# Seven products for eight in the up projections of two SwiGLU halves, on eight cores

**Profile.** The page is one execution under the profiler, slowest core; times in us unless marked ns, Lnnn a source line. Parts: engine busy times, 40 slices in busy tenths (PEclk is TensorE's granted clock), DMA queues, the critical chain, the costliest instruction groups (busy, mean ns, idle before and its releaser), DMA issues.

```text
span 2838.2 us, 43288 instructions; the slowest of 8 cores (2826.9 to 2838.2 us)
## 1 busy us (share of the span) xinstructions
PE 2752.7 (97%) x17658; PEld 1674.5 (59%) x17658; DVE 934.6 (33%) x1383; ACT 358.9 (13%) x685; POOL 172.1 (6%) x227
## 2 busy tenths in 40 slices
PE   3999999999999999999999999899999999999998
PEld 1555555555555555655566666566666666666665
DVE  1333313322332235356711111243223333223333
ACT  2200000000000004433311111120000000000000
POOL 0000000000000000022211111000000000000000
PEclk9999999999999999999999999999999999999999
DMA  8543344334334328343374433544444433443323
GB/s 209 101 79 64 56 75 71 57 67 75 60 57 78 60 38 146 99 79 60 68 127 73 84 67 67 151 85 80 89 75 75 75 67 68 90 73 70 62 42 121
DMA packets 49288, 229.94 MB, mean 81 GB/s; under 512 B 4200, under 2 KB 17272, under 8 KB 34104
## 3 DMA queue, kind: packets, MB, share of 16 engines
q0 software_dynamic: 29744, 188.49, 38.6%
q1 hardware_dynamic: 18488, 38.58, 4.8%
q10 hardware_dynamic: 864, 0.11, 0.0%
HBM read 398.01 MB, written 18.39 MB: 147 GB/s over the span
## 4 chain that ended last, share of the span: by engine, by line
PE 93%; DMA 3%; DVE 2%; issue 1%; ACT 1%; ACTq 0%; DVEq 0%; SPq 0%
PE ps L277 45%; PE ps L295 23%; PE ps L500 8%; PE ps L399 5%; PE ps L507 4%; PE ps L523 3%; PE ps L343 3%; DMA stT<-sconv 2%; DMA RM<-xsp 1%; DVE RM L756 1%; PE ps L364 1%; DVE RM L738 1%; PE ps L255 0%; PE ps L425 0%; ACT RM L564 0%
## 5 line engine op out<-in xcount | busy, mean ns | idle before, releaser
L277 PE MATMUL ps<-RM 128*128 128x390 bf16 (+3 forms) x8256 | 1297.3, 320 | 16.5 <-DVE RM L738 15.0
L277 PEld LDWEIGHTS ps<-RM 128*128 128x128 bf16 x8256 | 805.6, 98 | 504.7 <-issue 26.0
L295 PE MATMUL ps<-RM 128*128 128x390 bf16 (+3 forms) x4128 | 684.7, 318 | 10.0 <-DVE RM L756 7.8
L756 DVE SCALAR_TENSOR_TENSOR RM<-ps,RM 128x780 f32<-128x780 f32 (+3 forms) x528 | 487.8, 924 | 213.8 <-PE ps L295 213.4
L295 PEld LDWEIGHTS ps<-RM 128*128 128x128 bf16 x4128 | 370.0, 97 | 318.5 <-issue 129.7
L747 DVE TENSOR_TENSOR RM<-RM,ps 128x390 bf16<-128x390 f32 (+3 forms) x258 | 138.6, 538 | 1109.5 <-PE ps L277 1098.9
L582 ACT ACTIVATE RM<-ps 128x390 f32<-128x390 f32 (+3 forms) x258 | 123.4, 478 | 1767.0 <-PE ps L277 1767.0
L500 PE MATMUL ps<-RM 128*128 128x346 bf16 (+1 forms) x1536 | 233.6, 310 | 2.4 <-DVE RM L874 2.4
L500 PEld LDWEIGHTS ps<-RM 128*128 128x128 bf16 x1536 | 150.1, 98 | 78.2 <-issue 2.8
L399 PE MATMUL ps<-RM 128*128 128x346 bf16 (+1 forms) x1152 | 176.7, 312 | 0.2 <-DVE RM L874 0.2
L399 PEld LDWEIGHTS ps<-RM 128*128 128x128 bf16 x1152 | 109.7, 98 | 69.3 <-issue 14.3
(11 more groups left out here) (96 smaller groups left out, 612.2 us busy)
## 6 DMA issues: line engine op xcount, KB each, us to landing
RM<-w_up POOLq DMA_DIRECT2D x86, 1024.0 KB, 9.7
RM<-w_dn POOLq DMA_DIRECT2D x20, 2048.0 KB, 16.5
RM<-w_gate POOLq DMA_DIRECT2D x16, 1536.0 KB, 13.4
RM<-w_conv POOLq DMA_DIRECT2D x8, 1536.0 KB, 12.9
RM<-w_o POOLq DMA_DIRECT2D x4, 2048.0 KB, 25.1
RM<-x SPq DMA_DIRECT2D x8, 780.0 KB, 35.8
RM<-xsp SPq DMA_DIRECT2D x8, 692.0 KB, 12.7
y<-RM SPq DMA_DIRECT2D x16, 346.0 KB, 3.3
```

The lines of the kernel that those rows point to most:

```text
L277: ins = e.q.matmul(bank(bks[part], n=n), lhsT=W[:, part, k, :], rhs=HID[fi][:, k, o:o + n], start=(k == 0), stop=(k == 15))
L295: ins = e.q.matmul(bank(b0 + j, n=n), lhsT=W[:, cl, (2 * i + j) * 128:(2 * i + j + 1) * 128], rhs=ACTO[fi][:, cl, o:o + n], start=(cl == 0 ...
L756: e.q.scalar_tensor_tensor(out=xs, in0=two(4 + 2 * (d % 2), n), scalar=0.5, in1=xs, op0=ALU.mult, op1=ALU.add).then_inc(*ADD.mark((fi, d)))
```

**Starting point.**

| | us |
|---|---|
| median of 3 runs | 3133.02 |
| lowest and highest of them | 2840.88 and 3170.95 |
| the profiled execution's own time | 2839.78 |
| its span in the trace (slowest core) | 2838.2 |
| TensorE matmuls, busy | 2752.7 (97%) |
| TensorE weight loads, busy | 1674.5 (59%) |
| VectorE, busy | 934.6 (33%) |
| ScalarE, busy | 358.9 (13%) |
| GpSimd, busy | 172.1 (6%) |

**Computes.**

```python
def half_ffn(x, g, w_up, w_down):
    h = rms_norm(x, g)
    gate, up = jnp.split(h @ w_up, 2, axis=-1)
    return x + 0.5 * ((jax.nn.silu(gate) * up) @ w_down)

def layer_forward(x, conv_prefix, attend, g_ffn1, w_up1, w_down1, g_mix, w_in, q_g, k_g,
                  conv_w, w_conv_out, w_attn_out, w_o, g_ffn2, w_up2, w_down2):
    x = half_ffn(x, g_ffn1, w_up1, w_down1)
    h = rms_norm(x, g_mix)
    xc, bg, cg, q, k, v, gate_c, gate_a = project(h, w_in, q_g, k_g)
    conv_out, new_conv = short_conv(xc, bg, cg, conv_prefix, conv_w, w_conv_out)
    attn, new_k, new_v = attend(q, k, v)
    attn_out = attn @ w_attn_out
    x = x + (gate_c * conv_out + gate_a * attn_out) @ w_o
    x = half_ffn(x, g_ffn2, w_up2, w_down2)
    return x, new_conv, new_k, new_v
```

**Change tried.** The tokens are cut into four equal slices (292 columns in the first block, 260 in the second), and two neighbouring slices are taken together as a pair. For a chunk, the gate and the up weights, each split in two halves of k (A11 and A12, A21 and A22), and a pair's hidden values, split likewise (B11 and B21 of the even slice, B12 and B22 of the odd one), form a product of two 2x2 block matrices. In place of its eight block products (64 matmuls of one slice's width) seven are run (56 matmuls), on sums of the blocks, by Winograd's scheme. VectorE forms the sums of the weights (S1 to S4, four per chunk, 128 x 1024 elements each) and, once per block and pair, the sums of the hidden values (T1 to T4). The results share terms. To pass them on, ScalarE copies a bank into another bank or into SBUF between the products, and TensorE goes on accumulating in the bank that was seeded so; VectorE adds two more terms. Per chunk and pair ScalarE runs six operations (before, for two slices: two) and VectorE four (before: two) besides the two sums of weights. Each unit of work, a "quad", has four banks, and two quads alternate over the eight banks. The first three chunks of the first block, over all four slices, are still computed by the plain form. Matmul operands are fp16 in place of bf16 where the blocks, the projections and the gates are concerned; the down weights are loaded in four quarters per group, from a layout arranged on the host; the down projection, the gates and the output projection run over four slices. The ring of raw up weights holds three chunks in the first block for most of its length. The core of the diff:

```diff
-FS = [[(0, 390), (390, 780), (780, 1168)], [(128, 476), (476, 822), (822, 1168)]]
+FS = [[(292 * s, 292 * s + 292) for s in range(4)], [(128 + 260 * s, 388 + 260 * s) for s in range(4)]]
...
-            def up(fi, c, s, woven=False):
...
-                for part, k in ([(part, k) for k in range(16) for part in range(2)] if woven else [(part, k) for part in range(2) for k in range(16)]):
...
-                    ins = e.q.matmul(bank(bks[part], n=n), lhsT=W[:, part, k, :], rhs=HID[fi][:, k, o:o + n], start=(k == 0), stop=(k == 15))
-                    if k == 15:
-                        ins.then_inc(*(UPU if part else UPG).mark((fi, u)))
...
+            def product(fi, c, p, bk, aname, bname, start, done, key):
+                A = upw(fi, c, aname).rearrange("p (k c) -> p k c", k=8)
+                T = TH[fi][p]
+                n = 2 * fi
+                for k in range(8):
+                    if bname == "B11":
+                        e.wait_ge(HT, (n, 2 * p, k))
+                    elif bname == "B21":
+                        e.wait_ge(HT, (n, 2 * p, 8 + k))
+                    elif bname == "B22":
+                        e.wait_ge(HT, (n, 2 * p + 1, 8 + k))
+                    else:
+                        e.wait_ge(TT, (n, p, bname, k // 4))
+                    ins = e.q.matmul(bank(bk, n=W[fi]), lhsT=A[:, k, :], rhs=T[:, TSLOT[bname], k, :], start=(start and k == 0), stop=(k == 7), skip_group_check=True)
+                ins.then_inc(*done.mark(key))
+            def quad(fi, q, g, mid=None):
+                c, p = QUADS[fi][q]
+                B = base(fi, q)
+                first = q - QIDX[fi][quads_of(fi, g)[0]]
+                key = (fi, q)
+                e.wait_ge(LUP[upslot(fi, c)], (fi, c))
+                if q >= 2:
+                    e.wait_ge(O2, (fi, q - 2))
+                if g and first < 2:
+                    e.wait_ge(ADD, (fi, g - 1, (29, 31)[first]))
+                elif q < 2 and fi == 0:
+                    e.wait_ge(ACTP, NP - 1)
+                elif q == 0:
+                    e.wait_ge(XO, 63)
+                elif q == 1:
+                    e.wait_ge(LNX, (2, 3))
+                product(fi, c, p, B + 3, "A11", "B11", True, P1, key)
+                if q >= 2:
+                    e.wait_ge(SGB, (fi, q - 2))
+                e.wait_ge(SW, (fi, c, "S1"))
+                product(fi, c, p, B + 2, "S1", "T1", True, P5, key)
+                if mid is not None:
+                    mid()
+                e.wait_ge(SW, (fi, c, "S2"))
+                e.wait_ge(C1, key)
+                product(fi, c, p, B + 3, "S2", "T2", False, P6, key)
+                product(fi, c, p, B, "A12", "B21", False, P2, key)
+                e.wait_ge(SW, (fi, c, "S3"))
+                e.wait_ge(C6, key)
+                product(fi, c, p, B + 3, "S3", "T3", False, P7, key)
+                e.wait_ge(SW, (fi, c, "S4"))
+                e.wait_ge(O1, key)
+                product(fi, c, p, B + 2, "S4", "B22", False, P3, key)
+                e.wait_ge(C7, key)
+                product(fi, c, p, B + 1, "A22", "T4", False, P4, key)
...
+            def quad(fi, q, g):
+                B, n, key = base(fi, q), W[fi], (fi, q)
+                ucp, s5, zs, sga, sgb = TMP[fi]
+                first = q - QIDX[fi][quads_of(fi, g)[0]]
+                e.wait_ge(P1, key)
+                if g and first < 2:
+                    e.wait_ge(ADD, (fi, g - 1, (29, 31)[first]))
+                e.q.activation(out=bank(B, n=n), in_=bank(B + 3, n=n), func=AF.Copy).then_inc(*C1.mark(key))
+                e.wait_ge(P5, key)
+                if q:
+                    e.wait_ge(O2, (fi, q - 1))
+                e.q.activation(out=s5[:, :], in_=bank(B + 2, n=n), func=AF.Copy).then_inc(*C5.mark(key))
+                e.wait_ge(P6, key)
+                e.q.activation(out=ucp[:, :], in_=bank(B + 3, n=n), func=AF.Copy).then_inc(*C6.mark(key))
+                e.wait_ge(P2, key)
+                if q:
+                    e.wait_ge(MA, (fi, q - 1))
+                elif fi == 0:
+                    e.wait_ge(ACTP, NP - 1)
+                e.q.activation(out=sga[:, :], in_=bank(B, n=n), func=AF.Silu).then_inc(*SGA.mark(key))
+                e.wait_ge(P7, key)
+                e.q.activation(out=bank(B + 1, n=n), in_=bank(B + 3, n=n), func=AF.Copy).then_inc(*C7.mark(key))
+                e.wait_ge(P3, key)
+                e.q.activation(out=sgb[:, :], in_=bank(B + 2, n=n), func=AF.Silu).then_inc(*SGB.mark(key))
...
+            def tsum(n, p, name, h):
+                T = TH[nfi(n)][p]
+                b11, b21, b22, t3, t1, t2, t4 = (T[:, TSLOT[x], 4 * h:4 * h + 4, :] for x in ("B11", "B21", "B22", "T3", "T1", "T2", "T4"))
+                if name == "T1":
+                    e.wait_ge(HT, (n, 2 * p, 4 * h + 3))
+                    e.wait_ge(HT, (n, 2 * p + 1, 4 * h + 3))
+                    ins = e.q.tensor_tensor(out=t1, in0=t3, in1=b11, op=ALU.subtract)
+                elif name == "T2":
+                    e.wait_ge(HT, (n, 2 * p + 1, 4 * h + 11))
+                    e.wait_ge(TT, (n, p, "T1", h))
+                    ins = e.q.tensor_tensor(out=t2, in0=b22, in1=t1, op=ALU.subtract)
+                elif name == "T4":
+                    e.wait_ge(HT, (n, 2 * p, 4 * h + 11))
+                    e.wait_ge(TT, (n, p, "T2", h))
+                    ins = e.q.tensor_tensor(out=t4, in0=b21, in1=t2, op=ALU.subtract)
+                else:
+                    e.wait_ge(HT, (n, 2 * p + 1, 4 * h + 11))
+                    if n == 0:
+                        e.wait_ge(UPU, PLAIN.index((2, 2 * p + 1)))
+                    ins = e.q.tensor_tensor(out=t3, in0=b22, in1=t3, op=ALU.subtract)
+                ins.then_inc(*TT.mark((n, p, name, h)))
+            def tsums(n, p):
+                for name in ("T1", "T2", "T3", "T4"):
+                    tsum(n, p, name, 0)
+                    tsum(n, p, name, 1)
+            def wsum(fi, c, name):
+                back = len(WSLO[fi])
+                e.wait_ge(LUP[upslot(fi, c)], (fi, c))
+                if (c - back, 1) in QIDX[fi]:
+                    e.wait_ge(P4, (fi, QIDX[fi][c - back, 1]))
+                if name == "S1":
+                    ins = e.q.tensor_tensor(out=upw(fi, c, "S1"), in0=upw(fi, c, "A21"), in1=upw(fi, c, "A22"), op=ALU.add)
+                elif name == "S3":
+                    ins = e.q.tensor_tensor(out=upw(fi, c, "S3"), in0=upw(fi, c, "A11"), in1=upw(fi, c, "A21"), op=ALU.subtract)
+                elif name == "S2":
+                    e.wait_ge(SW, (fi, c, "S1"))
+                    ins = e.q.tensor_tensor(out=upw(fi, c, "S2"), in0=upw(fi, c, "S1"), in1=upw(fi, c, "A11"), op=ALU.subtract)
+                else:
+                    e.wait_ge(SW, (fi, c, "S2"))
+                    ins = e.q.tensor_tensor(out=upw(fi, c, "S4"), in0=upw(fi, c, "A12"), in1=upw(fi, c, "S2"), op=ALU.subtract)
+                ins.then_inc(*SW.mark((fi, c, name)))
+            def wsums(fi, c):
+                for name in ("S1", "S3", "S2", "S4"):
+                    wsum(fi, c, name)
...
+            def quad(fi, q, g):
+                c, p = QUADS[fi][q]
+                B, n, key = base(fi, q), W[fi], (fi, q)
+                ucp, s5, zs, sga, sgb = TMP[fi]
+                e.wait_ge(C5, key)
+                e.wait_ge(C6, key)
+                e.q.tensor_tensor(out=bank(B + 2, n=n), in0=ucp[:, :], in1=bank(B + 2, n=n), op=ALU.add).then_inc(*O1.mark(key))
+                e.wait_ge(C7, key)
+                e.q.tensor_tensor(out=zs[:, :], in0=s5[:, :], in1=bank(B + 3, n=n), op=ALU.add).then_inc(*O2.mark(key))
+                e.wait_ge(SGB, key)
+                e.wait_ge(O2, key)
+                if g:
+                    e.wait_ge(DN, (fi, g - 1, 31))
+                e.q.tensor_tensor(out=ACTO[fi][:, c % 4, n * (2 * p + 1):n * (2 * p + 2)], in0=sgb[:, :], in1=zs[:, :], op=ALU.mult).then_inc(*MB.mark(key))
+                e.wait_ge(SGA, key)
+                e.wait_ge(P4, key)
+                e.q.tensor_tensor(out=ACTO[fi][:, c % 4, n * 2 * p:n * (2 * p + 1)], in0=sga[:, :], in1=bank(B + 1, n=n), op=ALU.mult).then_inc(*MA.mark(key))
...
+            for g in range(11):
+                for c, p in quads_of(0, g):
+                    if c + 1 < NCH:
+                        for name in (("S2", "S4") if p else ("S1", "S3")):
+                            wsum(0, c + 1, name)
+                    quad(0, QIDX[0][c, p], g)
+                if g < 10:
+                    for l in range(32):
+                        down(0, g, l)
```

More of the change, by code:

```diff
@@ L97, in group, with quads_of @@
     return range(4 * g, min(4 * g + 4, NCH))
+def quads_of(fi, g):
+    if g == 0:
+        return [(3, 0), (3, 1)] if fi == 0 else [(0, 0), (1, 0), (2, 0), (0, 1), (1, 1), (2, 1), (3, 0), (3, 1)]
+    return [(c, p) for c in group(g) for p in range(2)]
+QUADS = [[cp for g in range(11) for cp in quads_of(fi, g)] for fi in range(2)]
```

(223 more changed lines are left out.)

666 lines of the change are left out of this document (332 added, 334 removed), and 3 rows, old and new, of the table SIGNALS.

**After the run.** New time over old: 0.954, so faster.

The kernel after takes 2704.57 us (median of 10 runs, 2700.68 to 2729.95), the kernel before 2842.2 us (median of 10): a ratio of 0.954, 95% interval 0.951 to 0.957. In single executions of all these kernels but one, one die ran at a lower clock and the time was longer; the ratios, and the times given as "about", leave those executions out.

What follows compares the result with a forecast made beforehand. TensorE was taken to bound both blocks, so fewer matmuls meant less time. The terms summed as 2840.9 - 130 + 27 + 10 + 15 + 10 = 2773 us, likeliest 2770, range 2705 to 2860.

Steps and rivals of the forecast that it cites:

- The up part, 130 us less: Up matmuls of both blocks: 4864 at 127 ns and 4816 at 114, together 1167 us, 130 less.
- The down part, 27 us more: Down matmuls of both blocks: same columns cut into 5504 matmuls, spaced 9 ns wider than up ones, 712 us, 27 more.
- The gates and the output projection, 10 us more: In these two stages, four slices instead of three add some 10 us.
- The sums of hidden values at both starts, 15 us: At the starts of both blocks, VectorE forms these sums in series, adding some 15 us.
- Small gaps in the quads, 10 us: Small gaps in 166 quads of the up part add some 10 us; steady quads should hide their hand-offs.
- VectorE busy for 5.5 us per quad: Per quad, four operations of 0.52 us and two weight sums of 1.7 each stay under TensorE's 6.4 to 7.1 us.
- The strongest way to slower, four hand-offs each 0.2 us too long: In 166 quads, copy, semaphores and matmul drain exceed one product: 133 us, time 2906 us; chance of slower 0.16.

**Why the prediction came out on the right side, and 65 us too high.**

**The main cause of the faster time is that seven block products are run in place of eight.** With eight products, and none of the sums and copies that seven need, in the otherwise unchanged kernel after, the time is 2829 us (ratio 0.996 to the kernel before); with seven it is 2705. The up matmuls fell by 124.7 us of busy time, from 1297.3 to 1172.6. **The second cause is the deeper ring of PSUM banks in the down part**, which takes four pairs instead of two: alone in the kernel before it takes off 34 us (ratio 0.988); taken back in the kernel after it costs 88 us on cores at the same clock (a span of 2787.4 us against 2699.6). The rest, four slices instead of three with all that comes with them, costs 21 us (2829 us with eight products against 2808 with the deeper ring alone); no run separates its parts. fp16 has no part in it: with bf16 the kernel takes 2703 us. Taken in this order, the ring, the slices, the seven products, the steps are -34, +21 and about -125 us, and make up the measured -137.6; in narrow slices the ring by itself is worth the 88.

The forecast gave 2770 us as the likeliest time and 2705 came out. Its terms added up to 68 us less, and the spans differ by 138.6: 71 us are to be explained. Step by step:

- *The up part, 130 us less.* Close: 124.7. The spacings interpolated from matmuls of 346 and 256 columns were 127 and 114 ns; the trace has 564.2/4480 = 126 at 292 columns and 546.0/4816 = 113 at 260. The 384 matmuls of the plain form at the start, priced at the same 127 ns, took 162 (62.4 us).
- *The down part, 27 us more.* Wrong, and the step that failed: it took 29.6 us less, and it waited 0.3 us in place of 10.0. With its waits it is 39 us less where 27 more were forecast, so 66 us of the 71 lie here. The forecast saw that down matmuls lie 9 ns further apart than up ones (165.9 against 157.1 ns) and carried the 9 ns over as a property of the down part. It was a wait: a pair of banks came back only after VectorE's addition, 0.97 us and its hand-offs, and with two pairs each second unit of eight matmuls began some 140 ns late. The full change widens that ring to four pairs, and the forecast left that line without a price. With the ring of four alone in the kernel before, the down part fell from 684.7 to 653.7 us, 158.4 ns for a matmul. The waits view hardly shows such a wait: a matmul is drawn 318 ns long while the next one can start after 165, so the delay lies under the drawn length. Only 7.8 us of idle time were put down to VectorE there.
- *The gates and the output projection, 10 us more.* Too high: the gates grew by 3.5 us and the output projection shrank by 2.8. With the projections to q, k and v (4.7 more) and the stage of convolution and attention (0.4 more), the four middle stages grew by 5.8 us.
- *The sums of hidden values at both starts, 15 us.* Too low: without the sums, 1328 matmuls more at their steady spacings would cost 157 us and cost 127.5, so that the starts are worth some 30 us, an estimate from these two kernels. TensorE waited 18.8 us for the weight sum S1, queued on VectorE behind hidden values and their sums, and 4.4 for another operation of VectorE. Beside that the granted clock over the first 46 us of the second block was 0.78, TensorE having been idle for 0.5 to 11.7 us at a time. The eight-product kernel did 406 matmuls in that stretch at a clock of 1.00, this one 181. The second block became 61.5 us shorter and the first 82.9.
- *Small gaps in the quads, 10 us.* None: over the steady part of the second block the up matmuls lie 112.2 ns apart with seven chained products and 112.1 with eight unchained ones. That this term and the one before, 25 us together, nearly meet the 26 us by which the waits of the up part grew (from 16.5 to 28.2 for the products and 14.2 for the plain form) is luck: one was too high and the other too low. ScalarE's copies took 0.37 to 0.39 us at 260 columns and VectorE's sum 0.43, each behind a product of 0.9 us, as the forecast said they should.
- *VectorE busy for 5.5 us per quad.* Too high, though nothing hung on it: a weight sum took 0.69 us where 1.7 was put, so VectorE needs 4 x 0.43 + 2 x 0.69 = 3.1 us. The forecast took its price from an operation on fp32. The Trainium skill, "VectorE: DVE Perf Modes", section "The perf-mode tier table", gives a tensor_tensor on bf16 operands in SBUF twice the rate of one on fp32 (1224 against 2293 ns for 2048 elements). By that table, an estimate for 1024 elements is about half of 1224, 0.61 us. The trace agrees in kind: 1024 elements of fp16 took 684 to 693 ns, 0.67 ns each; with bf16, 683 to 693.
- *The strongest way to slower, four hand-offs each 0.2 us too long.* It didn't happen: copies of 0.37 to 0.39 us end well within a product of 0.9 us, and the spacing shows no loss.

**What to carry to other kernels.**

Divide a group's busy time by its count and compare the result with that of a sister group of the same width: an excess of a few ns per matmul (9 here) may be a wait for a PSUM bank at every second unit, which a list of waits hardly shows (7.8 us of some 32); count the banks in the ring before you call it a property of the shape. Narrower slices can need deeper rings, since part of the consumer's time doesn't shrink with them: a ring of two cost 38 us with three slices and 89 with four. A scheme that trades matmuls for sums pays where another engine is idle anyway (VectorE went from 33% to 50%), and what it lost here it lost at the start of a stage, where an engine that works in order does the large sums ahead of the small one that TensorE waits for.

**What the runs showed of the hardware.**

- The clock after short waits: at the start of the second block the granted clock went down to the lower of its two levels (1.2 in place of 2.4 GHz) twice, for 6.8 and 13.6 us, each time in a wait of TensorE (6.79 and 11.67 us); at that level a matmul of 260 columns took 209 to 211 ns in place of 112. The mean over 1820 to 1866 us was 0.78, and over the next 46 us 1.00. The whole-kernel clock went from 0.997 to 0.999 before to 0.989 to 0.991 after. With eight products, and no such waits at the start of the second block, it was 0.994 to 0.997.
- The cost of a narrower matmul: 126 ns at 292 columns and 113 at 260, beside weight loads of 97 to 98 ns each. TensorE's weight loads were busy for 77% of the span in place of 59%, and no slower spacing came of it.
